# Compressing a paged cache: pieces staged three steps ahead, transposes between the products, side jobs at the end of a step

## The chip, the cores and the metric

The kernel runs on one NeuronCore of a Trainium2 chip. The metric is the device time of one launch in microseconds: 3833.35 us before (median of 3 runs, 3832.52 to 3838.26).

## The reference, cut to what matters

One inference step of a one-layer hybrid decoder for a prompt of 1024 tokens and for 8 sequences that decode one token each over a paged cache of 8192 tokens. The change touches only the part that compresses the cache of the 8 sequences, for keys and for values:

```python
past = kv_pages[page_table]                       # 64 pages of 128 tokens for each of 8 sequences
pieces = kv.reshape(b, 512, 16, 2, 64)            # 16 tokens, 2 groups, 64 channels
hid = sum(jnp.einsum('bncgd,cdf->bngf', pieces[:, p:p + 511] + pe_r[p], w1_r[p]) for p in range(2))
out = jnp.einsum('bngf,fd->bngd', gelu(hid), w2)  # 256 hidden channels -> 64
```

So each of 511 overlapping blocks of 32 tokens is multiplied with a 2048 x 256 weight, once for keys (kv = 0) and once for values (kv = 1). The position term is the same for all blocks, so it is a bias of 256 numbers for each of the two.

## The kernel before

`cache_compress` is the first stage of the program; a barrier ends it, and nothing of the later stages overlaps it. It works through 16 items (t = 0 to 15: the keys of 8 sequences, then the values) of 8 steps each (j = 0 to 7, kk = 8t + j). A step handles two of the 16 token positions. The even and the odd blocks of an item need three products instead of four, with the second operand the odd pieces, and two differences of even and odd pieces (m = 0, 1, 2); each is done in three passes over float32 split in a high and a low part (cxH, cxL and cwH, cwL), for two halves c of the hidden channels: 2 x 3 x 3 = 18 matmuls of 128 x 512 in a step.

Five engines each run an order written out by hand in one block, held together by semaphores:

- SyncE and GpSimd (`load_pages`, issue at L233) load the 64 pages of an item, 24 and 40 DMAs of 64 KB, into one of two buffers `raw`. Items 0 and 1 are loaded at once; from item 2 on they wait until TensorE has turned the whole item before the last.
- TensorE (`turn`, L276) transposes the pieces of step kk + 2 at the start of step kk (8 transposes to banks 6 and 7), then does the 9 matmuls of c = 0, then perhaps a side job, then the 9 of c = 1 (`products`, helper line L2008). The side jobs also use banks 6 and 7, so each waits until ScalarE has emptied them: at j = 3 `second` (the product with w2, L295 for keys, L301 for values, of the item before), at j = 4 `modulation` (L310, a slice of the conditioning projection that later stages need), at j = 5 `modulation_turn` (L317).
- ScalarE copies the transposed pieces to `cy` (`stage`, four instructions, L380) and rounds them to the high part (`round_x`, L388), applies the gelu (L414), copies bank 1 or 4 aside (`aside`, L410) and issues the loads of the weights `cwc` (L392) and of the 2 MB slices `wada` (L400).
- VectorE forms the two differences of a step (L482, L483), the low part (`rest_x`, L487), and at an item's end the sums of the banks (L504, L505). `cy` has two buffers, and the differences stand in it too.

The weights come in 8 chunks of 256 KB for keys and 8 for values. Before the loop, all 16 are loaded, because the bias of both (`peb`, L335) is made there; the chunks for values are loaded a second time at t = 7, j = 1 to t = 8, j = 0, and take the place of those for keys.

Of the kernel before, what the change touches and what calls it, by code (L numbers as in the profile page):

```python
# [31 lines left out]
P = 128  # L32
D = 1024
T = 1024
B = 8
# [6 lines left out]
G = 2  # L42
# [129 lines left out]
def cache_compress(k):  # L172
# [22 lines left out]
    s_kst = [k.sem(f"s_c_kst{j}") for j in range(2)]  # L195
    s_wa, s_ad, s_ads, s_adT, s_mod, s_modA = (k.sem(f"s_c_{x}") for x in ("wa", "ad", "ads", "adT", "mod", "modA"))
    NW = 3 * NJ
    with ExitStack() as ctx:
# [11 lines left out]
        y = k.sb("cy", [P, 2, 4, G, HP + 4], ctx=ctx)  # L210
        xH = k.sb("cxH", [P, 2, 3, G * HP], F32R, ctx=ctx)
        xL = k.sb("cxL", [P, 2, 3, G * HP], F32R, ctx=ctx)
        m2 = k.sb("cm2", [P, 2, G, HP], ctx=ctx)
        vrow, perow = m2[0:NVEC, 0, 0, 0:P], m2[0:32, 1, 0, 0:P]
        hs = k.sb("chs", [P, 2, G, NPIECE], ctx=ctx)
        kc_vc = k.sb("kc_vc", [P, 2, NPIECE], ctx=ctx)
# [18 lines left out]

        def chunk(n):

            return min(n // NJ, 1), n % NJ

        @block.sync  # L240
        def _(sp):
# [6 lines left out]
            for j in range(2):  # L248
                sp.wait_ge(s_kst[j], 16 * B)
# [15 lines left out]
        def _(pe):  # L265
# [13 lines left out]
            def products(kk, c):  # L279
                t, j = kk // NJ, kk % NJ  # L280
                if j == 0 and t:
                    pe.wait_ge(s_eo, 4 * (t - 1) + 2 * c + 2)
                f = slice(P * c, P * c + P)
                for m, bank in ((1, 0), (0, 1), (2, 2)):
                    mm = mm3(pe, k.bank[3 * c + bank][:, :], (wH[:, j, m, f], wL[:, j, m, f]),
                             (xH[:, kk % 2, m, :], xL[:, kk % 2, m, :]), j == 0, j == NJ - 1)
                return mm
# [42 lines left out]
            for n in range(2 * NJ):  # L330
                kv, j = chunk(n)
                pe.wait_ge(s_wc[n % 2], 16 * (n // 2 + 1))
                for c in range(2):
                    for r in range(2):
                        mm = pe.matmul(k.bank[2 * kv + c][:, 0:1], wc[:, n % 2, 1 + r, P * c:P * c + P],  # L335
                                       peT[:, 16 * kv + 8 * r + j:16 * kv + 8 * r + j + 1], start=(j == 0 and r == 0), stop=(j == NJ - 1 and r == 1))
                mm.then_inc(s_wpe, 1)
            turn(0)
            turn(1)
            pe.wait_ge(s_w2, 32)  # L340
            pe.wait_ge(s_peb, 4)
            for kk in range(NK):
                t, j = kk // NJ, kk % NJ
                if kk + 2 < NK:
# [6 lines left out]
                    turn(kk + 2)  # L351
                if t in (0, B):
                    pe.wait_ge(s_wl, (0 if t == 0 else NJ) + j + 1)
                pe.wait_ge(s_l, kk + 1)
                mm = products(kk, 0)
                if j == NJ - 1:
                    mm.then_inc(s_m, 1)
                if j == 3 and t:
                    pe.wait_ge(s_x, 2 * (kk + 2) + 1)
                    second(t - 1)  # L360
                if j == 4:
                    pe.wait_ge(s_x, 2 * (kk + 2) + 2)
                    modulation(t)
                if j == 5:
                    pe.wait_ge(s_x, 2 * (kk + 2) + 2)
                    modulation_turn(t)
                mm = products(kk, 1)
                mm.then_inc(s_used, 1)
# [3 lines left out]
        def _(act):  # L372
            def stage(kk):

                for odd in range(2):
                    act.wait_ge(s_tr, 2 * kk + odd + 1)
                    if kk >= 2:
                        act.wait_ge(s_l, kk - 1)
                    for g in range(G):
                        ins = act.activation(y[HD * odd:HD * odd + HD, kk % 2, 0:2, g, 0:HP],  # L380
# [3 lines left out]
            def round_x(kk):  # L384
                act.wait_ge(s_d, 2 * kk + 2)
                if kk >= 2:
                    act.wait_ge(s_used, kk - 1)
                act.activation(xH[:, kk % 2].rearrange("p m (g n) -> p (m g) n", g=G), y[:, kk % 2, 1:4, :, 0:HP].rearrange("p m g n -> p (m g) n"), ACT.Copy).then_inc(s_h, 1)  # L388

            def load_chunk(n):  # L390
                kv, j = chunk(n)
                act.dma_start(wc[:, n % 2, 1:3, :], w1_v[kv][j]).then_inc(s_wc[n % 2], 16)  # L392

            def round_w(n, j):
                act.wait_ge(s_ws, j + 1 if n < NJ else NJ + j + 1)
                act.activation(wH[:, j].rearrange("p m f -> p (m f)"), wc[:, n % 2].rearrange("p m f -> p (m f)"), ACT.Copy).then_inc(s_wh, 1)
# [5 lines left out]
            def aside(t, c):  # L402
# [5 lines left out]
                if t:  # L408
                    act.wait_ge(s_eo, 4 * (t - 1) + 2 * c + 2)
                act.activation(m2[:, c].rearrange("p g n -> p (g n)"), k.bank[3 * c + 1][:, :], ACT.Copy).then_inc(s_m2, 1)  # L410

            def gelu(t, c):
                act.wait_ge(s_eo, 4 * t + 2 * c + 2)
                act.activation(hs[:, c, :, 0:NCMP], hs[:, c, :, 0:NCMP], ACT.Gelu_apprx_tanh, bias=k.peb[:, t // B, c:c + 1]).then_inc(s_gelu, 1)  # L414

            def store(t):
                act.wait_ge(s_kcs, t + 1)
                b = t % B
                if t < B:
                    act.dma_start(k.kcT_d[:, b, :], kc_vc[:, t % 2, :]).then_inc(s_kst[t % 2], 16)  # L420
                else:
                    act.dma_start(k.vc_d[:, b, :, :].rearrange("p t d -> p (t d)"), kc_vc[:, t % 2, :]).then_inc(s_kst[t % 2], 16)
# [12 lines left out]
            load_wada(0)  # L435
            for n in range(2 * NJ):
                if n < NJ:
                    round_w(n, n)
                    act.wait_ge(s_wl, n + 1)
# [3 lines left out]
            stage(0)  # L443
            stage(1)
            round_x(0)
            for kk in range(NK):
                t, j = kk // NJ, kk % NJ
                if t and j == 0:
# [3 lines left out]
                if kk + 2 < NK:  # L452
                    stage(kk + 2)
                if t and j in (1, 2):
                    gelu(t - 1, j - 1)
                if j == 4:
                    act.wait_ge(s_ad, t + 1)
                    act.activation(adas, k.bank[7][:, :], ACT.Copy).then_inc(s_ads, 1)
                    if t + 1 < NI:
                        load_wada(t + 1)  # L460
                if t and j == 5:
                    store(t - 1)
                if j == NJ - 1:
                    aside(t, 0)
                if t == B - 1 and j or t == B and j == 0:
                    n = 2 * NJ + (j - 1) % NJ
                    act.wait_ge(s_used, kk)
                    round_w(n, n % NJ)
                    if n + 2 < NW:
                        act.wait_ge(s_wl, n - NJ + 1)  # L470
# [7 lines left out]
        def _(dve):  # L478
            def differences(kk):
                dve.wait_ge(s_x, 2 * kk + 2)  # L480
                o = y[:, kk % 2, 1, :, 0:HP]
                dve.tensor_tensor(y[:, kk % 2, 2, :, 0:HP], y[:, kk % 2, 0, :, 0:HP], o, ALU.subtract).then_inc(s_d, 1)  # L482
                dve.tensor_tensor(y[:, kk % 2, 3, :, 0:HP], y[:, kk % 2, 0, :, 1:HP + 1], o, ALU.subtract).then_inc(s_d, 1)  # L483

            def rest_x(kk):
                dve.wait_ge(s_h, kk + 1)
                dve.tensor_tensor(xL[:, kk % 2].rearrange("p m (g n) -> p (m g) n", g=G), y[:, kk % 2, 1:4, :, 0:HP].rearrange("p m g n -> p (m g) n"),  # L487
                                  xH[:, kk % 2].rearrange("p m (g n) -> p (m g) n", g=G), ALU.subtract).then_inc(s_l, 1)
# [5 lines left out]
            def rest_w(n, j, count):  # L494
                dve.wait_ge(s_wh, count)
                dve.tensor_tensor(wL[:, j].rearrange("p m f -> p (m f)"), wc[:, n % 2].rearrange("p m f -> p (m f)"),
                                  wH[:, j].rearrange("p m f -> p (m f)"), ALU.subtract).then_inc(s_wl, 1)

            def sums(t, c):
# [4 lines left out]
                dve.tensor_tensor(hs[:, c, :, 0:NPIECE:2], bank[0], m2[:, c], ALU.add).then_inc(s_eo, 1)  # L504
                dve.tensor_tensor(hs[:, c, :, 1:NCMP:2], bank[1][:, :, 0:HP - 1], m2[:, c, :, 0:HP - 1], ALU.add).then_inc(s_eo, 1)  # L505
# [11 lines left out]
            dve.tensor_reduce(sel[:, :], k.ident[:, :].rearrange("p (q r) -> p r q", q=4)[:, 0:9, :], AX.X, ALU.add).then_inc(s_z, 1)  # L517
            for n in range(NJ):
                sum_w(n)
                rest_w(n, n, n + 1)  # L520
            dve.wait_ge(s_wpe, 2 * NJ)
            for kv in range(2):
                for c in range(2):
                    dve.tensor_copy(k.peb[:, kv, c:c + 1], k.bank[2 * kv + c][:, 0:1]).then_inc(s_peb, 1)
# [3 lines left out]
            for kk in range(NK):  # L528
                t, j = kk // NJ, kk % NJ
                if t and j == 0:  # L530
                    sums(t - 1, 1)
                if kk + 1 < NK:
# [3 lines left out]
                if t == B - 1 and j or t == B and j == 0:  # L536
                    n = 2 * NJ + (j - 1) % NJ
                    sum_w(n)
                    rest_w(n, n % NJ, n - NJ + 1)
                if kk + 2 < NK:  # L540
                    differences(kk + 2)
                if t and j == 3:
                    dve.wait_ge(s_sec, t)
                    if t >= 3:
# [2021 lines left out]
```

## Time and profile before

| | |
|---|---|
| time of the profiled execution | 3830.12 us |
| its span, first to last instruction | 3828.5 us |
| median of 3 runs | 3833.35 us |
| busy in the span: TensorE, weight loads, VectorE, ScalarE, GpSimd | 83%, 68%, 38%, 28%, 14% |
| first and last matmul of the loop's products | 124.2 us and 975.9 us (start) |

The busy share of TensorE is an average over stages with different limits; the stage that the change touches lies in the first 25% of the span, and is to be read from its own rows. Idle time in a row stands before an instruction, with the engine whose semaphore ended it. Matmuls overlap in the records (a duration of 0.39 us at a distance of 0.23 us), so the length of a step is read from starts to starts.

### The profile page before, as it was taken

To read this page: it belongs to the slowest core of one execution; us is meant where nothing else is said; L and a number is where in the kernel's file an instruction comes from. 1 tells how busy PE (TensorE), PEld (TensorE's weight loads), DVE (VectorE), ACT (ScalarE), POOL (GpSimd) and SP (SyncE) were. 2 spreads that over 40 slices of the span, in tenths; PEclk is the share of its full clock that TensorE was granted. 3 is DMA by queue.
4 is the path that set the end of the run, shared out by engine and by line. 5 is a ranking of instruction groups with operands and counts; after the bars stand their busy time and mean duration, and the time that the engine had idled before them with its cause. 6 is when DMAs were issued, how large, how long until landed. Compare 5 with 4: busy or idle time off the path is not lost. (4 is left out here: it accounts for less than half of the span.)

```text
span 3828.5 us, 48930 instructions
## 1 busy us (share of the span) xinstructions
PE 3169.2 (83%) x16580; PEld 2619.4 (68%) x16580; DVE 1473.5 (38%) x3211; ACT 1089.9 (28%) x1825; POOL 529.7 (14%) x819
## 2 busy tenths in 40 slices
PE   2899989999599545969999835789988699999996
PEld 1666667777365434647777612688878599999995
DVE  1455555455400462014555521131122543444445
ACT  0566666666300120003344300021110411111112
POOL 5244434441000000000000057100000000000000
PEclk9999999999799665987788955589999799999998
DMA  8477776773410104021000113031112211111111
GB/s 126 93 131 131 133 117 123 123 131 64 177 30 0 23 3 154 34 84 61 12 8 9 44 52 105 23 110 40 48 68 104 63 43 49 49 38 60 33 33 44
DMA packets 252594, 265.50 MB, mean 69 GB/s; under 512 B 48490, under 2 KB 205662, under 8 KB 251528
## 3 DMA queue, kind: packets, MB, share of 16 engines
q1 hardware_dynamic: 188814, 159.88, 17.0%
q0 software_dynamic: 37376, 59.36, 8.3%
q10 hardware_dynamic: 26234, 44.28, 4.0%
q8 instruction: 73, 1.20, 0.1%
q14 instruction: 97, 0.79, 0.1%
HBM read 234.81 MB, written 32.48 MB: 70 GB/s over the span
## 5 line engine op out<-in xcount | busy, mean ns | idle before, releaser
L233 POOL DMA_DIRECT2D raw<-in_cache_nsa_kv x640 | 380.9, 595 | 511.7 <-issue 480.9
L2008 PE MATMUL bank<-u2H,fwiH 128*128 128x344 f32 x1056 | 338.4, 320 | 38.2 <-DVE fwiL L2384 38.2
L2008 PE MATMUL bank<-u2H,fwiL 128*128 128x344 f32 x1056 | 337.8, 320 | 0.0
L2008 PE MATMUL bank<-u2L,fwiH 128*128 128x344 f32 x1056 | 337.8, 320 | 0.0
L487 DVE TENSOR_TENSOR cxL<-cy,cxH 128x1536 fp32r<-128x1536 f32 x128 | 225.0, 1759 | 288.4 <-ACT cxH L388 288.4
L2008 PE MATMUL bank<-cxH,cwH 128*128 128x512 f32 x768 | 324.8, 423 | 12.8 <-DVE chs L505 10.4
L380 ACT ACTIVATE cy<-bank 64x512 f32<-64x512 f32 x512 | 302.7, 591 | 41.9 <-PE bank L276 32.9
L2008 PE MATMUL bank<-cxH,cwL 128*128 128x512 f32 x768 | 308.7, 402 | 0.0
L2008 PE MATMUL bank<-cxL,cwH 128*128 128x512 f32 x768 | 307.7, 401 | 0.0
L388 ACT ACTIVATE cxH<-cy 128x1536 fp32r<-128x1536 f32 x128 | 190.5, 1489 | 243.0 <-PE bank L2008 163.1
L2008 PEld LDWEIGHTS bank<-u2H,fwiH 128*128 128x128 f32 x1056 | 199.4, 189 | 38.7 <-issue 38.7
L2008 PEld LDWEIGHTS bank<-u2H,fwiL 128*128 128x128 f32 x1056 | 199.3, 189 | 0.0
L2008 PEld LDWEIGHTS bank<-u2L,fwiH 128*128 128x128 f32 x1056 | 198.9, 188 | 0.0
L2008 PEld LDWEIGHTS bank<-cxH,cwH 128*128 128x128 f32 x768 | 148.3, 193 | 68.5 <-issue 34.7
L2008 PE MATMUL bank<-guH,gwgH 128*128 128x344 f32 x480 | 160.8, 335 | 15.9 <-DVE guT L2157 15.9
L2008 PEld LDWEIGHTS bank<-cxH,cwL 128*128 128x128 f32 x768 | 148.6, 194 | 33.9
L2008 PE MATMUL bank<-fhH,fwoL 128*128 128x344 f32 x528 | 169.6, 321 | 0.0
L1999 DVE SCALAR_TENSOR_TENSOR xT<-bank,modT,xT 128x344 f32<-128x344 f32 (+1 forms) x264 | 148.6, 570 | 53.2 <-PE bank L2008 53.2
L2008 PE MATMUL bank<-fhH,fwoH 128*128 128x344 f32 x528 | 168.8, 320 | 0.0
L2008 PE MATMUL bank<-fhL,fwoH 128*128 128x344 f32 x528 | 168.7, 320 | 0.0
L2392 DVE TENSOR_TENSOR fhm<-bank,fsl 128x344 f32<-128x344 f32 x66 | 34.1, 517 | 344.7 <-ACT fsl L2367 344.7
L2008 PEld LDWEIGHTS bank<-cxL,cwH 128*128 128x128 f32 x768 | 149.0, 194 | 25.8
(455 smaller groups left out, 5886.8 us busy)
## 6 DMA issues: line engine op xcount, KB each, us to landing
raw<-in_cache_nsa_kv POOLq DMA_DIRECT2D x640, 64.0 KB
raw<-in_cache_nsa_kv SPq DMA_DIRECT2D x384, 64.0 KB
wada<-in_w_ada ACTq DMA_DIRECT2D x12, 2048.0 KB, 8.0
fwi<-in_w_ffn_in SPq DMA_DIRECT2D x44, 512.0 KB, 3.8
fwo<-in_w_ffn_out SPq DMA_DIRECT2D x22, 512.0 KB
gwg<-in_w_in SPq DMA_DIRECT2D x20, 512.0 KB, 3.9
wada<-in_w_ada_final ACTq DMA_DIRECT2D x4, 2048.0 KB, 8.7
cwc<-in_cmp_w ACTq DMA_DIRECT2D x24, 256.0 KB, 8.3
```

Of the source, the lines that this page charges most:

```text
L233: eng.dma_start(raw[8 * q:8 * q + 8, t % 2, nt], pages[bass.ds(at[n], 1), :, :, P * kv:P * kv + P] .rearrange("o n s c -> (o n) s c")).the ...
L380: ins = act.activation(y[HD * odd:HD * odd + HD, kk % 2, 0:2, g, 0:HP], k.bank[6 + odd][HD * g:HD * g + HD, :].rearrange("p (i r) -> p r i ...
L388: act.activation(xH[:, kk % 2].rearrange("p m (g n) -> p (m g) n", g=G), y[:, kk % 2, 1:4, :, 0:HP].rearrange("p m g n -> p (m g) n"), ACT ...
L487: dve.tensor_tensor(xL[:, kk % 2].rearrange("p m (g n) -> p (m g) n", g=G), y[:, kk % 2, 1:4, :, 0:HP].rearrange("p m g n -> p (m g) n"), ...
L1999: dve.scalar_tensor_tensor(out=x, in0=bank[:, 0:w], scalar=k.modT[:, bass.ds(gate + c, 1), 0:1].rearrange("p o b -> p (o b)"), in1=x, op0= ...
L2008: mm = pe.matmul(out, a[x], b[y], start=start and n == 0, stop=stop and n == 2)
L2392: dve.tensor_tensor(hm[:, u % 2, :], k.bank[2 * (u % 2) + 1][:, 0:GT], sl[:, u % 2, :], ALU.mult).then_inc(s_hm, 1)
```

## The change

Pieces are turned and staged three steps ahead instead of two (`cy` has three buffers and holds only the even and odd pieces; the differences go to a buffer `cd` of two). The transposes stand inside the products of c = 0, after the first two of three. `round_x` and `rest_x` are split: the odd pieces (m = 0) first, the two differences after. The side jobs move from the middle of a step to its end, and what empties their banks to the beginning of the next step. VectorE forms the differences before the low part, not behind it. `cm` (the copy aside) and `kc_vc` have one buffer instead of two. At the start, the pages of item 1 wait for all of item 0, only the 8 chunks for keys are loaded, and the first slice `wada` is loaded after the first pieces are rounded. The bias for values is made chunk by chunk in the loop, at the end of the steps in which the chunks are loaded anyway.

```diff
         def load_pages(eng, et, t, sem):
+            if t == 1:
+                eng.wait_ge(s_psp[0], 64 * len(MINE[ET.SP]))
+                eng.wait_ge(s_pool[0], 64 * len(MINE[ET.Pool]))
             if t >= 2:
                 eng.wait_ge(s_tr, 2 * NJ * (t - 1))
...
+        def switch(t, j):
+            return NJ + (j - 1) % NJ if t == B - 1 and j or t == B and j == 0 else None
...
-            for n in range(2 * NJ):
-                kv, j = chunk(n)
...
-            turn(0)
-            turn(1)
+            for n in range(NJ):
+                bias(n, 0, 1).then_inc(s_wpe, 1)
+            for kk in range(3):
+                turn(kk)
...
             for kk in range(NK):
                 t, j = kk // NJ, kk % NJ
-                if kk + 2 < NK:
...
-                    turn(kk + 2)
+                if j == 0 and t:
+                    pe.wait_ge(s_eo, 4 * (t - 1) + 2)
...
+                pe.wait_ge(s_l, 2 * kk + 1)
+                product(kk, 0, 0, 1)
+                pe.wait_ge(s_l, 2 * kk + 2)
+                product(kk, 0, 1, 0)
+                if kk + 3 < NK:
...
+                    turn(kk + 3)
+                mm = product(kk, 0, 2, 2)
...
+                if j == 0 and t:
+                    pe.wait_ge(s_eo, 4 * (t - 1) + 4)
+                for m, bank in ((0, 1), (1, 0), (2, 2)):
+                    mm = product(kk, 1, m, bank)
+                mm.then_inc(s_used, 1)
+                if j in (3, 4, 5):
+                    pe.wait_ge(s_x, 2 * min(kk + 3, NK - 1) + 2)
                 if j == 3 and t:
-                    pe.wait_ge(s_x, 2 * (kk + 2) + 1)
                     second(t - 1)
...
-                mm = products(kk, 1)
-                mm.then_inc(s_used, 1)
+                n = switch(t, j)
+                if n is not None:
+                    pe.wait_ge(s_x, 2 * (kk + 3) + 2)
+                    bias(n, 7 if j == 3 else 6, 0).then_inc(s_wpe1, 1)
...
             def round_x(kk):
-                act.wait_ge(s_d, 2 * kk + 2)
                 if kk >= 2:
                     act.wait_ge(s_used, kk - 1)
+                act.wait_ge(s_x, 2 * kk + 2)
+                act.activation(xH[:, kk % 2, 0, :]...).then_inc(s_h, 1)
+                act.wait_ge(s_d, 2 * kk + 2)
+                act.activation(xH[:, kk % 2, 1:3, :]...).then_inc(s_h, 1)
...
             for kk in range(NK):
                 t, j = kk // NJ, kk % NJ
+                if j == 5:
+                    act.wait_ge(s_ad, t + 1)
+                    act.activation(adas, k.bank[7][:, :], ACT.Copy).then_inc(s_ads, 1)
+                    if t + 1 < NI:
+                        load_wada(t + 1)
                 if t and j == 0:
                     aside(t - 1, 1)
                 if kk + 1 < NK:
                     round_x(kk + 1)
+                if j == NJ - 1:
+                    aside(t, 0)
+                if kk + 3 < NK:
+                    stage(kk + 3)
                 if t and j in (1, 2):
                     gelu(t - 1, j - 1)
...
+                    act.wait_ge(s_used, kk + 1)
+                    round_w(n)
+                    if n + 2 < 2 * NJ:
+                        act.wait_ge(s_wl, n + 1)
+                        act.wait_ge(s_wpe1, n - NJ + 1)
                         load_chunk(n + 2)
```

What the diff does to the order of the instructions, at three places. TensorE, step j = 4 of the first item, before: `bank<-ident,raw` is the last group of transposes, `cxH`, `cxL` with `cwH`, `cwL` are the products of c = 0, `bank<-wada,cT` is the modulation.

```order
L276 MATMUL bank<-ident,raw 128x128 x3
L2008 MATMUL bank<-cxH,cwH 128x512 [waits s_c_l]
L2008 MATMUL bank<-cxL,cwH 128x512
L2008 MATMUL bank<-cxH,cwL 128x512
L2008 MATMUL bank<-cxH,cwH 128x512
L2008 MATMUL bank<-cxL,cwH 128x512
L2008 MATMUL bank<-cxH,cwL 128x512
L2008 MATMUL bank<-cxH,cwH 128x512
L2008 MATMUL bank<-cxL,cwH 128x512
L2008 MATMUL bank<-cxH,cwL 128x512
L310 MATMUL bank<-wada,cT 32x512 [waits s_c_wa,s_c_x]
L310 MATMUL bank<-wada,cT 32x512 x7
```

The same engine now, from the last product of c = 1 of step j = 4 on, into step j = 5:

```order
L2040 MATMUL bank<-cxH,cwH 128x512
L2040 MATMUL bank<-cxL,cwH 128x512
L2040 MATMUL bank<-cxH,cwL 128x512
L319 MATMUL bank<-wada,cT 32x512 [waits s_c_wa,s_c_x]
L319 MATMUL bank<-wada,cT 32x512 x7
L2040 MATMUL bank<-cxH,cwH 128x512 [waits s_c_l]
L2040 MATMUL bank<-cxL,cwH 128x512
L2040 MATMUL bank<-cxH,cwL 128x512
L2040 MATMUL bank<-cxH,cwH 128x512 [waits s_c_l]
L2040 MATMUL bank<-cxL,cwH 128x512
L2040 MATMUL bank<-cxH,cwL 128x512
L278 MATMUL bank<-ident,raw 128x128 [waits s_c_psp0,s_c_pool0,s_c_x,s_c_ads]
```

The modulation moved from the middle of the step, right behind the transposes whose copies it waits for, to its end; the transposes moved behind two products of the next step, and the wait for the next item's pages (`psp`, `pool`) with them.

ScalarE at the start, before: the loads of `w2` and of the first slice, then rounding and loading of the weight chunks.

```order
L434 DMA cw2<-in_cmp_w2 128x2x64 x2
L400 DMA wada<-in_w_ada 128x8x512
L396 ACT_TABLE_LOAD
L396 ACTIVATE cwH<-cwc 128x768 [waits s_c_ws]
L392 DMA cwc<-in_cmp_w1 128x2x256 [waits s_c_wpe,s_c_wl]
```

Now the slice comes behind the stage copies (L397) and the first two roundings (L405, L407):

```order
L397 ACTIVATE cy<-bank7 64x2x256
L405 ACTIVATE cxH<-cy 128x512 [waits s_c_x]
L407 ACTIVATE cxH<-cd 128x1024 [waits s_c_d]
L419 DMA wada<-in_w_ada 128x8x512
L405 ACTIVATE cxH<-cy 128x512 [waits s_c_x]
```

The 2 MB load left the place ahead of the third weight chunk in ScalarE's DMA queue.

GpSimd between the pages of item 0 and those of item 1, before (`pt` is the page table, ISA an address instruction):

```order
L233 DMA raw<-in_cache_nsa_kv 8x16x128
L229 TENSOR_LOAD pt
L229 ISA x8
L233 ISA
L233 DMA raw<-in_cache_nsa_kv 8x16x128
```

and now:

```order
L236 DMA raw<-in_cache_nsa_kv 8x16x128
L232 TENSOR_LOAD pt [waits s_c_pool0,s_c_psp0]
L232 ISA x8
L236 ISA
L236 DMA raw<-in_cache_nsa_kv 8x16x128
```

The queue stands still there until both engines' pages of item 0 are in.

## Rows read from the trace of the kernel before

**Rows 1.** Window: PE, PEld, DVE, ACT, POOL busy us; clock, DMA share, GB/s
```profile
124.00:977.00 853.00, 776.43 (x3976) 599.45 (x3976) 444.70 (x490) 553.53 (x718) 333.07 (x560) 0.97 0.64 114
```

**Rows 2.** Timeline, TensorE, one item: start us, busy us, instructions, idle before and releaser
```profile
397.95 1.94 PE L295 MATMUL bank<-chs,cw 128*64 128x512 f32 x8 [1.32 <-ACT cy L380]
...
402.00 1.03 PE L276 MATMUL bank<-ident,raw 128*128 128x128 f32 x8
...
406.24 1.92 PE L310 MATMUL bank<-wada,cT 128*32 128x512 f32 x16 [1.14 <-ACT cy L380]
...
410.27 1.03 PE L276 MATMUL bank<-ident,raw 128*128 128x128 f32 x8
...
414.37 1.06 PE L317 MATMUL bank<-csel,cscratch 128*128 128x9 f32 x8 [1.00 <-ACT cy L380]
...
417.44 1.04 PE L276 MATMUL bank<-ident,raw 128*128 128x128 f32 x8
...
422.43 1.03 PE L276 MATMUL bank<-ident,raw 128*128 128x128 f32 x8
```

**Rows 3.** Timeline, TensorE: the second product of a value item
```profile
622.82 3.79 PE L301 MATMUL bank<-cw,chs 128*128 128x64 f32 x32 [1.32 <-ACT cy L380]
```

**Rows 4.** Timeline, ScalarE, one step of the same item
```profile
384.61 1.49 ACT L388 ACTIVATE cxH<-cy 128x1536 fp32r<-128x1536 f32 x1 [1.36 <-DVE cy L483]
386.12 2.42 ACT L380 ACTIVATE cy<-bank 64x512 f32<-64x512 f32 x4
388.57 1.15 ACT L414 ACTIVATE chs<-chs,peb 128x1022 f32<-128x1022 f32 x1
```

**Rows 5.** Groups by line over the loop: count, busy us, mean ns, idle before
```profile
L487 DVE TENSOR_TENSOR cxL<-cy,cxH 128x1536 fp32r<-128x1536 f32 x128 | 225.0, 1759 | 288.4 <-ACT cxH L388 288.4
...
L504 DVE TENSOR_TENSOR chs<-bank,cm 128x512 f32<-128x512 f32 x32 | 22.0, 688 | 23.8 <-ACT cm L410 23.8
```

**Rows 6.** Timeline, start of the stage
```profile
12.83 0.38 ACTq L392 DMA_DIRECT2D cwc<-in_cmp_w  x1
...
38.94 0.43 DVE L492 TENSOR_TENSOR cwc<-cwc 128x256 f32<-128x256 f32 x1 [23.84 <-DMA cwc<-in_cmp_w]
...
81.73 0.43 DVE L492 TENSOR_TENSOR cwc<-cwc 128x256 f32<-128x256 f32 x1 [3.51 <-DMA cwc<-in_cmp_w]
...
111.28 3.57 PE L335 MATMUL bank<-peT,cwc 128*128 128x1 f32 x16 [1.66 <-DMA cwc<-in_cmp_w]
114.50 1.76 PEld L276 LDWEIGHTS bank<-ident,raw 128*128 128x128 f32 x8
...
124.20 0.76 PE L2008 MATMUL bank<-cxH,cwH 128*128 128x512 f32 x1 [2.28 <-DVE cxL L487]
```

**Rows 7.** DMA queue of SyncE: packets, MB, share, in 0:45, then 45:84, then 95:115
```profile
q1 hardware_dynamic: 1083, 0.52, 11.0%
...
q1 hardware_dynamic: 1467, 0.71, 19.3%
...
q1 hardware_dynamic: 2402, 1.16, 26.1%
```

**Rows 8.** Timeline, GpSimd: first and last issues of one page load
```profile
310.46 2.56 POOL L233 DMA_DIRECT2D raw<-in_cache_nsa_kv  x4 [11.26 <-issue]
...
347.62 2.56 POOL L233 DMA_DIRECT2D raw<-in_cache_nsa_kv  x4 [1.38 <-issue]
```

**Rows 9.** Windows: the 5 us in which that load ends (columns as Rows 1)
```profile
355.00:360.00 5.00, 4.40 (x29) 2.54 (x30) 1.29 (x2) 1.26 (x3) 0.00 (x0) 1.00 0.27 51
```

**Rows 10.** Tile raw: ns min/median/max of an issue, first and last start us
```profile
L233 POOL DMA_DIRECT2D raw<-in_cache_nsa_kv x640: 594/594/837, 4.8 to 893.8; - x160
```

**Rows 11.** Tile cxH: a third of the products, columns as before
```profile
L2008 PE MATMUL bank<-cxH,cwL x768: 387/393/632, 125.2 to 975.9; 128*128 128x512 f32 x192
```

**Rows 12.** Timeline, switch of weights: one chunk's issue and the sum that waits for it
```profile
535.89 0.37 ACTq L392 DMA_DIRECT2D cwc<-in_cmp_w  x1
...
553.93 0.43 DVE L492 TENSOR_TENSOR cwc<-cwc 128x256 f32<-128x256 f32 x1 [4.18 <-DMA cwc<-in_cmp_w]
```

More of the change, by code:

```diff
@@ L247, in _ @@
             nc.disable_value_cache = False
-            for j in range(2):
-                sp.wait_ge(s_kst[j], 16 * B)
+            sp.wait_ge(s_kst, 16 * NI)
         @block.gpsimd
@@ L277, in turn, with product, bias @@
                     mm.then_inc(s_tr, 1)
[L279 to L282, printed above, removed]
+            def product(kk, c, m, bank):
+                j = kk % NJ
                 f = slice(P * c, P * c + P)
-                for m, bank in ((1, 0), (0, 1), (2, 2)):
-                    mm = mm3(pe, k.bank[3 * c + bank][:, :], (wH[:, j, m, f], wL[:, j, m, f]),
-                             (xH[:, kk % 2, m, :], xL[:, kk % 2, m, :]), j == 0, j == NJ - 1)
+                return mm3(pe, k.bank[3 * c + bank][:, :], (wH[:, j, m, f], wL[:, j, m, f]),
+                           (xH[:, kk % 2, m, :], xL[:, kk % 2, m, :]), j == 0, j == NJ - 1)
+            def bias(n, bank, at):
+                kv, j = n // NJ, n % NJ
+                pe.wait_ge(s_wc[n % 2], 16 * (n // 2 + 1))
+                for c in range(2):
+                    for r in range(2):
+                        mm = pe.matmul(k.bank[bank + c * at][:, c * (1 - at):c * (1 - at) + 1], wc[:, n % 2, 1 + r, P * c:P * c + P],
+                                       peT[:, 16 * kv + 8 * r + j:16 * kv + 8 * r + j + 1],
+                                       start=(r == 0 and (j == 0 or at == 0)), stop=(r == 1 and (j == NJ - 1 or at == 0)))
                 return mm
@@ L434, in _ @@
                 act.dma_start(w2[:, kv], k.i["cmp_w2"][0, kv].rearrange("(c f) d -> f c d", f=P)).then_inc(s_w2, 16)
[L435 to L439, printed above, removed]
+            for n in range(NJ):
+                round_w(n)
+                act.wait_ge(s_wl, n + 1)
                 act.wait_ge(s_wpe, n + 1)
@@ L451, in _ @@
                     round_x(kk + 1)
-                if kk + 2 < NK:
-                    stage(kk + 2)
+                if j == NJ - 1:
+                    aside(t, 0)
+                if kk + 3 < NK:
+                    stage(kk + 3)
                 if t and j in (1, 2):
                     gelu(t - 1, j - 1)
[L456 to L460, printed above, removed]
                 if t and j == 5:
                     store(t - 1)
[L463 to L470, printed above, removed]
+                n = switch(t, j)
+                if n is not None:
+                    act.wait_ge(s_used, kk + 1)
+                    round_w(n)
+                    if n + 2 < 2 * NJ:
+                        act.wait_ge(s_wl, n + 1)
+                        act.wait_ge(s_wpe1, n - NJ + 1)
                         load_chunk(n + 2)
@@ L529, in _ @@
                 t, j = kk // NJ, kk % NJ
+                n = switch((kk - 1) // NJ, (kk - 1) % NJ) if kk else None
+                if n is not None:
+                    dve.wait_ge(s_wpe1, n - NJ + 1)
+                    dve.wait_ge(s_peb, 3) if n == NJ else dve.wait_ge(s_peb1, n - NJ)
+                    dve.tensor_tensor(k.peb[:, 1, :], k.peb[:, 1, :], k.bank[7 if (kk - 1) % NJ == 3 else 6][:, 0:2], ALU.add).then_inc(s_peb1, 1)
+                if t and j == 4:
+                    dve.wait_ge(s_sec, t)
+                    if t >= 2:
+                        dve.wait_ge(s_kst, 16 * (t - 1))
+                    dve.tensor_copy(kc_vc[:, :], k.bank[6][:, :]).then_inc(s_kcs, 1)
+                if j == 6:
+                    dve.wait_ge(s_adT, t + 1)
+                    m = slice(4 * t, 4 * t + 4)
+                    dve.tensor_tensor(k.modT[:, m, :], k.bank[7][:, 0:36].rearrange("p (c r) -> p c r", r=9),
+                                      k.vecT[:, m].unsqueeze(2).to_broadcast([P, 4, 9]), ALU.add).then_inc(s_mod, 1)
                 if t and j == 0:
                     sums(t - 1, 1)
+                if kk + 2 < NK:
+                    differences(kk + 2)
                 if kk + 1 < NK:
```

129 lines of the change are left out of this document (59 added, 70 removed).

## The prediction

> **What bounds the kernel now.** I read the window of the loop first. From 124 to 977 us TensorE is busy 776 of 853 us, at a mean granted clock of 0.97; GpSimd and the DMA engines (0.64) have room, ScalarE and VectorE too [rows 1]. So in this stage TensorE is the engine to fill, and the question is what keeps a step longer than its own matmuls. The timeline of TensorE over one item answers that. From one group of transposes to the next, a step without a side job takes 422.43 - 417.44 = 4.99 us, without a gap. The step with the modulation takes 8.27 us (402.00 to 410.27) and the one with its turn 7.17 us, and in front of each of the three side jobs TensorE is idle for 1.32, 1.14 and 1.00 us, released by ScalarE's copies `cy` [rows 2]: the job's bank is the one just filled by the transposes. That is 3.46 us in each of 16 items, 55 us. Then ScalarE's timeline: rounding waits 1.36 us for the differences, takes 1.49 us, and four copies take 2.42 us [rows 4]. With two buffers these follow each other in a ring of 5.27 us, 0.3 more than the 4.99 of TensorE, in about three steps per item (14 us). The clock: a mean of 0.97 between the level of 2.4 GHz and the one of 1.2 GHz means 6% of the loop at the lower, which costs half of that, 26 us [rows 1]. Together 95 us of the loop are not TensorE's work at full clock.
>
> Ahead of the loop the timeline of the start shows what is waited for. The third weight chunk is requested at 12.83 us and used at 38.94, the eighth is used at 81.73, the last of the 16 biases is made from 111.28 on, and the first transposes follow at 114.50; the first product runs at 124.20 [rows 6]. Until then the stage waits for transfers.
>
> **The start, worked out.** The slice of 2 MB leaves the queue in front of the third chunk, eight chunks are not loaded, and the pages of item 1 wait. After the slice the chunks came at (81.73 - 38.94)/5 = 8.6 us each, 17.1 a pair, beside the pages [rows 6]. Without it I put the second pair at 29 us, the third at 46. GpSimd issues a load of pages in 347.62 + 2.56 - 310.46 = 39.7 us [rows 8], so from about 45 us on only SyncE's pages are left, and the fourth pair should take 12 to 14 us: 60. SyncE's 24 pages are 1.57 MB. Beside GpSimd's pages its queue moved 0.52 MB in the first 45 us and 0.71 in the next 39; alone with the chunks 1.16 MB in 20 us [rows 7]. So 0.5 to 0.8 MB are in at 45 us and the rest takes 13 to 18 us: 58 to 63. I take 62 for both, and 1.8 for the last bias (16 of its matmuls took 3.57 [rows 6]): first transposes at 64 instead of 114.5. From there to the first product were 9.7 us. A third piece to copy adds 2.4 [rows 4], but only the first third has now to be rounded and its rest taken, which saves two thirds of 1.49 and 1.76 us [rows 4, 5]: 10. First product at 74: **50 us gained**. Bounds: no earlier than GpSimd's issue plus 7 us to land (issue ended at 350.2; in the window 355 to 360 the traffic ends [rows 8, 9]), 52 us, so a product at 64; no later than the pace beside both page queues for all pairs, a product at 84.
>
> That gain can't be lost to item 1 altogether: its pages start at 62 and need 39.7 + 7 us, so they are in at 109. Its first transposes stand in step 5: 74 + 2 (clock still low) + 5 x 4.99 + 2.1 + 1.4 = 104.5. With the slice now in the same stretch I charge 5.5 us of waiting.
>
> **A step and an item.** The 18 matmuls and 8 transposes stay, so 4.99 us is the floor of a step. A side job at the end costs its own stretch: modulation 8.27 - 4.99 - 1.14 = 2.14, its turn 1.18, `second` 1.94 + 0.2 [rows 2], for values 1.85 more [rows 3]. Its wait for the copies is covered if they end before the step does. In a plain step the transposes end at about 2.3 us (6 matmuls at 0.23, then 0.9); ScalarE has finished rounding at 1.8, copies until 4.5, and the step ends at 5.0: 0.5 us of cover. Rounding in two instructions adds 0.15 us to ScalarE, the split rest as much to VectorE; both are off the path by the third buffer, as each has over a step's time. If that cover failed, up to 3.46 us an item would come back.
>
> What is late next is the end of an item. Counted from the start of step 7: the copy aside must follow the last product of c = 0 (3.1 us), takes 0.6 (one of four copies in 2.42 [rows 4]) and now stands ahead of the stage copies, which end at 6.2; the second copy, now from one shared buffer, ends at 6.8. VectorE needs two sums of 0.69 [rows 5] after each: 5.1 and 8.2. Step 0 begins 0.15 late; its c = 1 again 0.15. The differences come behind the sums (9.6), the rest of the odd pieces at 10.3, of the differences at 11.5, so step 1 waits about 0.5 for its second product. The gelu of 1.15 us [rows 4] in steps 1 and 2 lies beside matmuls. An item of keys: 8 x 4.99 + 2.16 + 2.14 + 1.18 + 0.85 = 46.25 us; of values 48.1.
>
> The switch of weights: each of 8 steps gets a bias of 8 weight loads, 1.0 us (eight transposes take 1.03 [rows 2]) to 1.8 (half of 3.57 [rows 6]); I take 1.0 and 0.3 for the staging that is then late, 10.4. ScalarE now stands behind the step's end, the rest of the weights and the bias until it may ask for the chunk after next, which leaves 10 to 14 us for the transfer. One chunk beside pages took 18 us from issue to use [rows 12], a pair in the start 17.1: I charge 8 us (0 to 20). Behind that waiting load ScalarE has the rounding of the next step but one, which has 3 us of room.
>
> Loop: item 0 without `second`, at a clock that starts low, 46.0; items 1 to 8, 370.0; items 9 to 15, 336.7; no transposes in the last three steps, -2.7; switch 18.4; pages of item 1, 5.5. Sum 773.9. Before: 124.20 to 976.3 (start of the last product 975.9 [rows 6, 11]), 852.1. **Gain 78 us.** Check from the other side: the 95 us above, less 0.85 x 15, less 5.5 is 77; the switch cost about as much before. The later stages are not touched and follow a barrier.
>
> Total 128 us. The profiled execution took 3830.1 us, so 3702; the median of the runs shown is 3.2 higher: **3705 us**.
>
> **A rule weighed.** GpSimd's issues took 594 ns at least, 594 in the median, 837 at most, while VectorE was busy 52% of the loop [rows 10, 1]; no sign of a wait for VectorE. The Trainium skill (SBUF — State Buffer, section "SBUF: two separate sides") says that descriptors of a DMA issued from GpSimd can't be written while VectorE runs in a mode that takes the port they share. With VectorE at 57% in a shorter loop its rule would lengthen the page loads; by this trace it doesn't apply here, and its result is the second rival.
>
> **Rivals.**
> First, the waits come back in part: the cover of 0.5 us fails under jitter, or the chunks take 18 us each time. For it: that margin, and the switch steps. Against: in plain steps ScalarE works only 4.1 of 5 us. Half of the 55 us and 20 more for chunks: 3752. Chance 12%.
>
> Second, slower than before: the page loads set the pace. A load runs from the last transposes of item t (step 4) to the first of t + 2 (step 5 of the next item), 46.25 + 7.1 = 53.4 us; it takes 47 [rows 8, 9], and shorter items put the slices and chunks closer to it. Each us over 53.4 lengthens each of 15 items by one; from 62 us on the whole gain is gone. If each of the ten groups of four issues were held up once by a `rest_x` of 1.76 us [rows 5], a load would take 65, and the time would be 3705 + 15 x (65 - 53.4) = 3879. Against: rows 10. Chance 3%.
>
> Third, the clock. TensorE with fewer gaps should keep 2.4 GHz, and I count the 6% as gained. If a fifth of the loop's time ran at 1.2 GHz, 774/0.9 = 860 us instead of 774: 3791; from 28% on (774/0.86 = 900) the kernel would be slower than before. For it: the low level is in this loop today [rows 1]. Against: stretches with transposes, side jobs and products stand at 1.00 even with gaps in them [rows 9]. Chance 4%.
>
> **How the numbers follow.** 81% for the forecast, with its own range 3670 to 3740 (start 64 to 84, chunks 0 to 20, an item 1 us to either side). Into the range I take the first rival: 3665 to 3765. About 0.2%, 8 us, can be told from no change. Slower: the second rival and a third of the third with what I overlook, 4%; same 1%; faster 95%.
>
> **What would show it.** Right: first product at 64 to 84 us and the last at 830 to 860; TensorE's steps of 4.99 to 5.1 with no idle before the three side jobs; a clock of 0.99 or more in the loop; GpSimd's second load beginning near 62. Wrong: idle of TensorE released by `cy` or by pages, VectorE's rest of step 1 more than 1 us late, a chunk that TensorE waits for at every switch step. A gap in the start that stays beyond 84 us would undo the first term; items over 49 us the second.

## The result, and the profile after

The changed kernel takes 3797.88 us (median of 4 runs, 3769.23 to 3873.69) against 3833.09: a ratio of 0.9883, 95% interval 0.9838 to 0.9929. It is faster, by 35 us; 3705 us were forecast, with a range up to 3765, so 93 us of the expected gain of 128 are missing. The profiled execution is the longest of the four (3873.69 us), so its waits are larger than in the median one; the ratios here and below leave out executions more than 1.5% above the fastest of their kernel, which in the run without the hold are five of ten.

The window of the loop, as [rows 1] (PE, PEld, DVE, ACT, POOL busy; clock, DMA share, GB/s):

```profile
71.00:1027.00 956.00, 769.88 (x4040) 604.23 (x4040) 456.40 (x625) 558.37 (x841) 352.38 (x591) 0.90 0.68 107
```

TensorE has the same work as before (770 against 776 us), but the stretch is 103 us longer, where 78 less were forecast, and the clock fell from 0.97 to 0.90. The timeline of TensorE in an item that waits for nothing, as [rows 2]:

```profile
313.36 1.94 PE L304 MATMUL bank<-chs,cw 128*64 128x512 f32 x8
...
316.73 1.03 PE L278 MATMUL bank<-ident,raw 128*128 128x128 f32 x8
...
320.50 1.92 PE L319 MATMUL bank<-wada,cT 128*32 128x512 f32 x16
...
323.86 1.04 PE L278 MATMUL bank<-ident,raw 128*128 128x128 f32 x8
...
327.54 0.95 PE L326 MATMUL bank<-csel,cscratch 128*128 128x9 f32 x8
...
329.84 1.03 PE L278 MATMUL bank<-ident,raw 128*128 128x128 f32 x8
...
334.91 1.03 PE L278 MATMUL bank<-ident,raw 128*128 128x128 f32 x8
```

No row has an idle in front: the 3.46 us of [rows 2] are gone, and a plain step is 334.91 - 329.84 = 5.07 us. The start of the stage, as [rows 6]:

```profile
61.22 1.95 PE L278 MATMUL bank<-ident,raw 128*128 128x128 f32 x8
...
71.24 0.77 PE L2040 MATMUL bank<-cxH,cwH 128*128 128x512 f32 x1 [2.80 <-DVE cxL L510]
```

The first product runs at 71.24 instead of 124.20, 53 us earlier. What is new stands in the groups by line, and in a timeline of TensorE at step 5 of one item:

```profile
L278 PE MATMUL bank<-ident,raw 128*128 128x128 f32 x1024 | 143.3, 286 | 163.7 <-DMA raw<-in_cache_nsa_kv 162.4
```
```profile
275.31 1.94 PE L278 MATMUL bank<-ident,raw 128*128 128x128 f32 x8 [29.48 <-DMA raw<-in_cache_nsa_kv]
```

The first transposes of an item wait for its pages, 162.4 us in seven waits, all in step 5. Take them off and 3873.7 - 162.4 = 3711 us remain. So nearly the whole miss is one wait, and the question is why the pages come late; a second, smaller wait stands at the end of this section. First the order of the issues at a release of a buffer, before and after (start us, duration, queue):

```profile
408.24 0.37 ACTq L400 DMA_DIRECT2D wada<-in_w_ada  x1
411.35 0.34 ACTq L420 DMA_DIRECT2D kcT_d<-kc_vc  x1
413.03 3.35 SPq L233 DMA_DIRECT2D raw<-in_cache_nsa_kv  x4
413.35 2.56 POOL L233 DMA_DIRECT2D raw<-in_cache_nsa_kv  x4 [10.93 <-issue]
```
```profile
195.44 8.88 SPq L236 DMA_DIRECT2D raw<-in_cache_nsa_kv  x8
195.75 2.56 POOL L236 DMA_DIRECT2D raw<-in_cache_nsa_kv  x4 [53.26 <-issue]
198.43 0.38 ACTq L419 DMA_DIRECT2D wada<-in_w_ada  x1
```

The slice of 2 MB was 5 us ahead of the pages and is now 3 us behind them. Then the DMA queues (packets, MB, share; q1 is SyncE's, q10 ScalarE's, q0 GpSimd's) after, with the slice in flight (205 to 225 us) and, in the second fence, behind it (230 to 245):

```profile
q0 software_dynamic: 884, 1.23, 53.9%
q10 hardware_dynamic: 918, 1.84, 46.6%
q1 hardware_dynamic: 316, 0.15, 6.4%
```
```profile
q1 hardware_dynamic: 1192, 0.58, 37.0%
q0 software_dynamic: 639, 0.83, 29.8%
```

The same before, in the first 17 us of a page load (413 to 430), with the end of the slice that was asked for 5 us ahead of it:

```profile
q0 software_dynamic: 635, 0.90, 32.1%
q1 hardware_dynamic: 1085, 0.52, 31.4%
q10 hardware_dynamic: 619, 1.20, 18.7%
```

SyncE's pages get 0.15 MB in 20 us beside the slice, 7.5 GB/s, and 39 GB/s without it; before, 31 GB/s. While the slice is in flight the core's DMA engines are busy throughout (a share of 1.08, the last column but one), behind it for two thirds of the time:

```profile
205.00:225.00 20.00, 20.00 (x103) 16.16 (x103) 15.00 (x22) 16.02 (x26) 10.97 (x19) 1.00 1.08 163
230.00:245.00 15.00, 15.00 (x81) 9.76 (x80) 7.57 (x11) 9.09 (x15) 5.94 (x10) 1.00 0.67 95
```

The slice suffers too; its tile, after and then before:

```profile
DMA to landing us min/median/max: 7.9/28.7/40.0
```

```profile
DMA to landing us min/median/max: 7.7/8.0/25.6
```

The median went from 8.0 to 28.7 us. SyncE's issue of 24 pages takes 52 us (195.4 to 247.1) instead of 31, and the last page of this load lands at 275.1, after 80 us instead of 47. The loads that TensorE waited for took 56 to 91 us. In all seven waits it is a page of SyncE's that lands last: GpSimd's pages of an item are in 47 to 53 us after the start of the load, SyncE's after 49 to 91 (semaphore updates of the trace, items 1 to 13).

The second wait is for the weights. At the switch from keys to values TensorE waits 21.3 us for chunks; the forecast charged 8:

```profile
L293 PE MATMUL bank<-peT,cwc 128*128 128x1 f32 x64 | 8.9, 260 | 21.8 <-DMA cwc<-in_cmp_w 21.3 <-ACT cy L397 0.6
```
```profile
533.72 0.46 ACTq L419 DMA_DIRECT2D wada<-in_w_ada  x1
...
547.33 0.37 ACTq L411 DMA_DIRECT2D cwc<-in_cmp_w  x1
...
569.98 0.43 DVE L518 TENSOR_TENSOR cwc<-cwc 128x256 f32<-128x256 f32 x1 [18.13 <-DMA cwc<-in_cmp_w]
```

The last chunk was asked for 14 us behind a slice, on the same queue, and used 23 us later. This wait is still in the 3711.

### The profile page after: what moved, and what is told of

Read it like the earlier page. It is cut to its first block and busy times, and to the rows that moved or that the text cites. A ratio compares the mean times of both kernels' runs of the same rounds, so it can differ in the third digit from the quotient of the medians.

```text
span 3872.1 us, 49348 instructions
## 1 busy us (share of the span) xinstructions
PE 3137.6 (81%) x16580; PEld 2600.8 (67%) x16580; DVE 1483.8 (38%) x3346; ACT 1097.1 (28%) x1953; POOL 531.7 (14%) x819
## 5 line engine op out<-in xcount | busy, mean ns | idle before, releaser
L397 ACT ACTIVATE cy<-bank 64x512 f32<-64x512 f32 x512 | 303.9, 593 | 244.7 <-PE bank L278 237.8
L278 PE MATMUL bank<-ident,raw 128*128 128x128 f32 x1024 | 143.3, 286 | 163.7 <-DMA raw<-in_cache_nsa_kv 162.4
L278 PEld LDWEIGHTS bank<-ident,raw 128*128 128x128 f32 x1024 | 126.6, 148 | 185.7 <-issue 165.8
## 6 DMA issues: line engine op xcount, KB each, us to landing
wada<-in_w_ada ACTq DMA_DIRECT2D x12, 2048.0 KB, 28.7
```

Of the source, the lines that this page charges most:

```text
L278: mm = pe.transpose(k.bank[6 + odd][:, P * nt:P * nt + P], raw[:, t % 2, nt, 2 * j + odd, :], k.ident[:, :])
L397: ins = act.activation(y[HD * odd:HD * odd + HD, kk % 3, 0:2, g, 0:HP], k.bank[6 + odd][HD * g:HD * g + HD, :].rearrange("p (i r) -> p r i ...
```

## The experiments

Each ran beside the kernel before on the same chip. "Waits" is TensorE's idle time for pages and slices (L278 and L319, or the lines that answer to them) in the profiled execution; the last column is that execution's time less the waits.

| run | median us (range) | ratio [95%] | waits | time less waits |
|---|---|---|---|---|
| changed kernel | 3797.9 (3769-3874) | .988 [.984, .993] | 162.4 | 3711 |
| one slice | 3709.4 (3702-3739) | .968 [.965, .970] | 35.8 | 3703 |
| half slices | 3758.9 (3757-3766) | .981 [.978, .983] | 61.8 | 3704 |
| slice behind pages | 3806.8 (3792-3832) | .995 [.992, .998] | 89.5 | 3711 |
| first slice ahead | 3800.1 (3760-3813) | .989 [.982, .996] | 88.7 | 3710 |
| 16 pages on SyncE | 3781.0 (3765-3788) | .986 [.982, .989] | 74.2 | 3714 |
| slice in eighths | 3785.6 (3777-3805) | .986 [.984, .987] | 101.8 | 3703 |
| eighths, 16 pages | 3775.9 (3766-3783) | .984 [.982, .986] | 61.6 | 3718 |
| eighths, 28 pages | 3800.7 (3788-3804) | .990 [.988, .991] | 102.4 | 3698 |
| no hold | 3820.2 (3765-3862) | .989 [.986, .992] | 127.4 | 3732 |
| modulation earlier | 3778.2 (3711-3841) | unclear | 135.5 | 3705 |
| the same, 20 pages | 3742.8 (3713-3772) | .974 [.971, .978] | 48.4 | 3711 |

The last column is nearly the same in all of them, 3698 to 3718 us, around the 3705 of the forecast, which had 5.5 us of these waits; "no hold" starts its products 36 us later. The waits for weight chunks are still in it, 17 to 23 us in four kernels (the changed one, "first slice ahead", "16 pages", "no hold") and 4 to 8 in the others. One execution of each was profiled, so that the waits also make the spread of a kernel's executions is inferred. Of the intervals only those of one slice, half slices and the last row stand clear of the changed kernel's; by time alone the other kernels can't be told from it.

**Without the slices.** In the changed kernel slices 1 to 15 are not loaded; the modulation uses the first one 16 times.

```
-                pe.wait_ge(s_wa, 16 * (t + 1))
+                pe.wait_ge(s_wa, 16)
...
-                    if t + 1 < NI:
-                        load_wada(t + 1)
```

> The changed kernel, with slices 1 to 15 of the conditioning weights not loaded: the modulation of every item uses slice 0, so the outputs that depend on it are not the reference's. Theory A (the slice of 2 MB, now issued 2.7 us behind the start of a page load instead of 5 us ahead of it, starves SyncE's pages): page loads take 47 us again, no item waits for pages, loop about 71 to 830 us, time 3690 to 3710. Theory B (page loads cannot follow at 46 us an item whatever else is in flight): TensorE still waits for pages, time 3770 to 3800.

Measured: 3709.4. Its rows: the page waits, SyncE's issue of one load (start, duration), the window 200 to 860, and a third of the products as in [rows 11].

```profile
L278 PE MATMUL bank<-ident,raw 128*128 128x128 f32 x1024 | 138.7, 280 | 35.3 <-DMA raw<-in_cache_nsa_kv 33.0
```
```profile
183.72 31.54 SPq L236 DMA_DIRECT2D raw<-in_cache_nsa_kv  x24
```
```profile
200.00:860.00 660.00, 650.16 (x3515) 511.72 (x3516) 396.94 (x546) 486.77 (x735) 299.90 (x504) 0.99 0.61 90
```
```profile
L2038 PE MATMUL bank<-cxH,cwH x768: 390/398/776, 73.1 to 873.8; 128*128 128x512 f32 x192
```

24 pages are issued in 31.5 us again, the 33 us of waits that are left stand at item 1, beside slice 0, TensorE is busy 98.5% of the window, at a clock of 0.99 where the changed kernel had 0.90: its lower clock follows from its waits. TensorE waits 7.0 us for chunks instead of 21.3. 88 us of the missing 93 come back: the slices are the cause. The next run halves them.

```
+                h = DK if t == 0 else DK // 2
-                act.dma_start(wada[:, :, :], src).then_inc(s_wa, 16)
+                act.dma_start(wada[:, 0:h, :], src[:, 0:h, :]).then_inc(s_wa, 16)
```

Here half of each slice from 1 on is not loaded.

> The changed kernel with half of each of slices 1 to 15 loaded (1 MB instead of 2, the other half keeps slice 0, so outputs that depend on the modulation are not the reference's). Theory A: SyncE's pages take 40 to 44 us instead of 52, which brings most loads near their room of 53 us: 3725 to 3755. Theory C: the waits shrink in proportion to the bytes that do not fit, 3750 to 3765.

```profile
L278 PE MATMUL bank<-ident,raw 128*128 128x128 f32 x1024 | 140.6, 282 | 59.7 <-DMA raw<-in_cache_nsa_kv 57.9
```

3758.9, between 3709 (nothing) and 3798 (all): with the order kept, the price goes with the bytes, 50 us for the first MB of each slice and 39 for the second. In the profiled execution 44 of the 62 us of waits stand at item 1.

**The kernel before, with its slice behind the pages.** `load_wada(t + 1)` moved from step 4 to step 6.

```
+                if j == 6 and t + 1 < NI:
+                    load_wada(t + 1)
```

> The kernel before, with nothing changed but the place of the slice load in ScalarE's order: from step 4 to step 6, about 6 us behind the start of the page load instead of 5 us ahead. Theory A: the load of an item grows from 47 to 65 to 75 us, against room of 58, so items wait for pages, 3870 to 3950. Theory B: the item of 52 us leaves enough room, 3825 to 3842.

3863.96 against 3830.29, ratio 1.0083 (1.0055 to 1.0111): 32 to 34 us slower, less than expected. So the place of the slice alone costs, in the old kernel too, but only a third of it through the pages: SyncE's issue went from 31 to 47-57 us, items of 53 us leave room for most of it, and TensorE waits 12.2 us for pages. Most of the rest is one wait at the switch of weights, where the last chunk is now asked for 6 us behind a slice on ScalarE's queue:

```profile
594.54 0.43 DVE L492 TENSOR_TENSOR cwc<-cwc 128x256 f32<-128x256 f32 x1 [20.82 <-DMA cwc<-in_cmp_w]
...
600.88 1.12 PE L276 MATMUL bank<-ident,raw 128*128 128x128 f32 x4 [20.25 <-ACT cy L380]
```

Before, that sum waited 4.18 us [rows 12].

**Moving the slice.** Slices on SyncE's queue behind the pages of the next load:

```
+            for t in range(1, NI):
+                if t + 1 < NI:
+                    load_pages(sp, ET.SP, t + 1, s_psp)
+                sp.wait_ge(s_ad, t)
+                load_wada(t)
```

> The changed kernel, with the slices issued from SyncE's queue: slice 0 ahead of the pages of item 1, slice t behind SyncE's pages of item t + 1, when the modulation of item t - 1 is done. Same bytes. Theory A: SyncE's pages are in after some 31 us, the slice follows beside GpSimd's last ten us, 3695 to 3725. Theory B: as slow as the changed kernel, 3770 to 3800.

Missed: page waits fell to 5.9 us, but the modulation then waited 83.6 us for its slice.

```profile
L329 PE MATMUL bank<-wada,cT 128*32 128x512 f32 x256 | 42.5, 795 | 83.6 <-DMA wada<-in_w_ada 54.6 <-DMA wada<-in_w_ada_final 29.0
```

Only slice 0 moved, onto SyncE's queue between the pages of items 0 and 1:

```
+                if t == 0:
+                    sp.dma_start(wada[:, :, :], wada_v[:, :, 0:512]).then_inc(s_wa, 16)
```

> The changed kernel with slice 0 alone moved: issued by SyncE between its pages of items 0 and 1, instead of by ScalarE beside the pages of item 1. Theory A: TensorE's wait for the pages of item 1 falls from 50 us to 10 to 15, the later waits stay: 3745 to 3775. Theory C: the wait is made up for by later ones, 3780 to 3805.

Item 1's wait fell from 49 to 8 us, without a gain: 3800.1 against 3797.9. So later items should have waited longer, but that is not shown: they wait 81 us in this profile and 113 in that of the changed kernel, whose profiled execution was 76 us longer than its median. The same kernel as the changed one, but without the hold of item 1's pages:

> The changed kernel without the hold of item 1's pages: both engines load items 0 and 1 at once, as before the change. Theory A: the first product comes at 95 to 110 us instead of 71, but item 1 then needs no wait, so time moves by less than 15 us: 3785 to 3815. If the hold itself gains what the prediction gave it, 3830 to 3850.

3820.2 over 10 runs (3765 to 3862), between the two expectations, and 22 us above the changed kernel; the spread of 97 us leaves open whether the hold gains anything. The first product comes at 107.0, 36 us later, and item 1 waits for nothing. So while transfers set the pace, the loop seems to give back some of what the start gains; within that spread it is no more than a sign.

**The split of the pages, and the slice in pieces.** 16 pages on SyncE and 48 on GpSimd instead of 24 and 40:

> The changed kernel with 16 of 64 pages of an item on SyncE and 48 on GpSimd, instead of 24 and 40. Theory A: the starved queue has a third less to bring, GpSimd issues for 47 us, a load takes 55 to 60, time 3725 to 3760. Theory B: GpSimd's longer issue makes it no better, 3780 to 3830.

3781: a part at most. Then slices 1 to 15 in eight pieces, one or two per step (the core of the edit), with 24, 16 and 28 pages on SyncE:

```
+                if j >= 5 and t + 1 < NI:
+                    load_wada(t + 1, (j - 5,))
+                if t and j < 4:
+                    load_wada(t, ((3,), (4,), (5, 6), (7,))[j])
```

> Slices 1 to 15 are asked for in eight pieces of 256 KB, one or two at the end of a step from step 5 of an item to step 3 of the next; slice 0 stays whole, and the bytes are those of the changed kernel. Theory A (a block of 2 MB in flight beside the pages keeps SyncE's queue at 9 instead of 40 GB/s for the 28.7 us that it takes): each piece is in flight for a few us only, SyncE issues its 24 pages in 31 to 40 us again, and the time is 3720 to 3760. Theory C (an item's pages and slice together are more than the queues carry in 46 us, whatever the order: 0 MB of slice gave 3709, 1 MB 3759): 3780 to 3810, items of 52 us in the mean, SyncE's issue 45 us or more.

> As the one in eighths, and SyncE has 16 pages of an item, GpSimd 48. With 16 pages SyncE's queue is no longer the last (under A and C), but GpSimd issues 48 x 0.99 = 48 us and lands 7 later, 55 against a room of 53.4: every second item waits some 3 us or more, 3735 to 3790. If C holds in the form that only the sum of the bytes counts, the split is nothing and the time is that of the run in eighths.

> As the one in eighths, and SyncE has 28 pages of an item, GpSimd 36. If GpSimd's issue of 40 us sets a load's length as soon as the slice no longer starves SyncE's queue (A), a load takes 36 + 7 = 43 us and the waits go: 3705 to 3735. If SyncE's queue is the last one (C, and A where the pieces do not help), four more pages make it later by 4 x 1.3 us or more: 10 to 60 us slower than the run in eighths.

3785.6, 3775.9 and 3800.7: as theory C had it. SyncE's issue in the first of them still takes 36 to 56 us, so the pieces collide with the pages like the whole, and the last piece is late as well (its row):

```profile
L319 PE MATMUL bank<-wada,cT 128*32 128x512 f32 x256 | 39.0, 737 | 22.4 <-DMA wada<-in_w_ada 18.7 <-DMA wada<-in_w_ada_final 3.7
```

**The slice ahead of the pages again.** The modulation at the end of step 2, its turn in step 3, `second` in step 4; slice 0 as above.

```
-                if j == 4:
+                if j == 2:
                     modulation(t)
...
-                if j == 5:
+                if j == 3:
                     modulation_turn(t)
```

> The changed kernel with the modulation at the end of step 2, its turn at the end of step 3 and the second product at the end of step 4, so that slice t + 1 is issued at the beginning of step 3, about 7 us ahead of the page load that begins in step 4 and not 2.7 us behind it; slice 0 goes on SyncE's queue between the pages of items 0 and 1. Theory A (what counts is whether a slice is in flight while SyncE's pages are): SyncE issues its pages in 31 to 36 us, few waits for pages, 3700 to 3730. Theory C (the transfers of an item, pages and slice together, are more than the DMA engines carry in 46 us, wherever the slice stands): waits stay, 3760 to 3810.

Between 3711 and 3841 in four executions. In the profiled one, the longest, loads whose pages SyncE had all issued still came late: in one, SyncE's last issue ended at 354.5, the next slice was asked for at 354.3, and the last page landed at 400.6. A load of 47 us reaches past the place of the next slice, 36 us behind its start, and what then stands in SyncE's queue comes late. Hence four pages less for SyncE:

```
-        MINE = {ET.SP: [4 * nt + q for nt in range(4) for q in ((2, 3) if nt % 2 else (3,))]}
+        MINE = {ET.SP: [4 * nt + q for nt in range(4) for q in ((2, 3) if nt == 1 else (3,))]}
```

> The run with the modulation two steps earlier (slice ahead of the page load; 3710 to 3841 in its four executions), and SyncE has 20 pages of an item, GpSimd 44. In that run the long waits came where SyncE's last pages of one load still stood in its queue as the slice was asked for 36 us behind the load's start. With 20 pages SyncE is through after 26 to 35 us, and GpSimd issues 44 x 0.99 = 43.6 us and lands 7 later: 50.6 against 53.4 us of room. Theory A (the overlap with SyncE's queue is the price): waits under 30 us in all beyond item 0, 3705 to 3745 and a narrow spread. Theory C (pages and slice together are the price, whatever the order): 3760 to 3800, waits for pages or slices of 55 us or more.

```profile
L280 PE MATMUL bank<-ident,raw 128*128 128x128 f32 x1024 | 143.4, 286 | 49.2 <-DMA raw<-in_cache_nsa_kv 48.4
```

3742.8, with all bytes loaded: better than both kernels (2.6% below before). SyncE issues a load in 26 to 39 us, from the fourth load on. What waits are left stand at item 1 (over half of them) and, 3 to 6 us each, in five later items, which they make 5 to 8 us longer; there GpSimd's pages are the last to land. So theory C, bytes alone, falls here as A, order alone, fell above. What fits the page waits of these runs is that it matters how much of SyncE's load is still queued while a slice is in flight. That is a reading, not shown by itself: this run changed the order and the split together, the order alone gave 3711 to 3841, a range that holds all of this run's times, and 20 pages with the slice in its changed place were not run.

## Why the prediction was wrong, and where it was right

**The start.** Forecast 50 us, measured 53. But the sentence "With the slice now in the same stretch I charge 5.5 us of waiting" was low by a factor of nine: the pages of item 1 landed at 151.6 instead of 109, and step 5 of item 0 waited 49 us. Before, the first transposes of item 1 stood at 161.6, now at 151.9: 10 of the 53 us were left there.

**Steps and items.** Right. A plain step takes 5.07 to 5.18 us (forecast 4.99 to 5.1), an item of keys without waits 45.9 (46.25), of values 47.4 (48.1), counted between the first products of neighbouring items. The switch, read where no slices disturb it, makes items 7 and 8 17.4 and 3.2 us longer, 20.6 against 18.4. The clock is 0.99 there. In the changed kernel item 7 is 33 us longer (78.5): TensorE waits 21.3 us for chunks where 8 were charged, with a slice ahead of the last chunk in ScalarE's queue, and 7.0 without slices. This term was sized on a chunk that had pages beside it but no slice [rows 12]; it is the smaller part of the miss.

**The load of pages: the step that failed.** "A load runs from the last transposes of item t (step 4) to the first of t + 2 [...], 53.4 us; it takes 47" took the duration from a load that the slice had passed ahead [rows 8, 9]. The change moves both ends: the last transposes of an item go from step 5 to the first third of step 4, so the pages are released earlier, and the modulation goes to that step's end, so the slice is asked for later. The two changed places (408.24 and 413.03 before, 198.43 and 195.44 now). That was to be read from the order of the instructions; I saw it for item 1 alone and priced it at 5.5 us. Every later item has it too: the loads that TensorE waited for took 56 to 91 us instead of 47, and 162.4 us of waits came where 5.5 were charged. Without the slices the loads fit, and 3709 us were measured where 3705 were forecast.

**The rivals.** The second had the place and the effect (page loads set the pace, TensorE waits for `raw` in step 5), 3% and the wrong cause: its issue by GpSimd still takes 597 ns, the median, and 837 at most, so nothing holds GpSimd's instruction, as [rows 10] before.

```profile
L236 POOL DMA_DIRECT2D raw<-in_cache_nsa_kv x640: 597/597/837, 4.8 to 948.3; - x160
L236 SPq DMA_DIRECT2D raw<-in_cache_nsa_kv x384: 676/751/8146, 4.2 to 956.2; - x192
```

It is SyncE's issue that stands, up to 8.1 us. My formula for it, "each us over 53.4 lengthens each of 15 items by one", was too hard: a buffer is released in step 4, before the wait in step 5, so a wait gives the next load as much more room, and long and short items alternate (78.2, 45.9, 57.2, 51.5, 45.9 us for items 2 to 6). Of the first rival one half did not come, there is no idle in front of the side jobs; the other half, the late chunks, came in part (21.3 us in all, not 18 in each step). The third, the clock, came as a consequence only.

The Trainium skill (DMA: Bandwidth & Descriptors, section "Queues, rings and completion order") says that each DMA engine serves the queues with work in turn, a packet at a time. The traces agree in the direction, since a slice asked for behind the pages is served at once, with 1.84 of the 3.25 MB moved in those 20 us. Taken as equal turns with equally many pieces of data the rule does not give the size: with slice and pages in flight the profile counts 918 pieces of 2 KB for ScalarE's queue and 316 of some 500 bytes for SyncE's.

**Open.** Why SyncE's queue falls that far is not settled; the size of its pieces was not varied. Nor is it shown what makes equal executions differ by up to 130 us (modulation earlier). And how much of the best run is owed to the slice's place and how much to the four pages is not separated.

## What to carry to other kernels

When side work moves within a step, list for every DMA it issues what it now stands in front of and behind on the DMA engines, not only on its own queue: here one load that fell 8 us back, from ahead of another queue's transfers to behind them, in items that had become shorter, cost most of the gain. That holds for its own queue as well: weight chunks behind that load came late too. A transfer's duration read from the trace holds for the company it had there. And a schedule that makes an item shorter than its transfers need does not run at the new pace: price the transfers at the new period first.

## What the runs showed of the hardware

A 2 MB load that takes 8.0 us (median) when it is asked for just ahead of a page load took 28.7 when asked for just behind its start. In the load read above, SyncE's queue fell from 39 to 7.5 GB/s meanwhile, while GpSimd's moved 1.23 MB in those 20 us, 62 GB/s, against 55 without the slice. So these queues did not share the loss: SyncE's, with pieces of some 500 bytes, carried it; whether the size of the pieces or the kind of queue makes it so is open. With the slice ahead, 20 pages on SyncE gave a median of 3743 and 24 pages 3778, with ranges that overlap.
